# Twelve gate panels under a recurrence: seven block products in nine pieces a panel, in place of four plain halves

### What does this kernel compute?

```python
def trunk_layer(l, x, c, pos0, k_past, v_past, conv_prev, shift_prev, wkv_prev, pool_prev, P):
    ...
    x = x + 0.5 * g1 * swiglu(u, P['w_ffn_up'][l, 0], P['w_ffn_down'][l, 0])
    u = rmsnorm(x, ng[1]) * (1.0 + sc2) + sh2
    proj = u @ P['w_in'][l]
    p_conv, p_rwkv, p_pool, p_sb = jnp.split(proj, IN_SPLITS, axis=-1)
    y_a, conv_new = short_conv_mixer(p_conv, ...)
    y_b, shift_new, wkv_new = rwkv7_mixer(p_rwkv, ...)   # a recurrence over the tokens
    y_c, pool_new = pool_mixer(p_pool, ...)
    ...
    y_d = sb_attention(q, k_all, v_all, pos0, P['sb_bias'][l])
    merged = jnp.zeros_like(x)
    for i, y_i in enumerate((y_a, y_b, y_c, y_d)):
        merged = merged + jax.nn.sigmoid(u @ P['w_gate'][l, i]) * (y_i @ P['w_branch'][l, i])
    x = x + g2 * (merged @ P['w_out'][l])
    u = rmsnorm(x, ng[2]) * (1.0 + sc3) + sh3
    x = x + 0.5 * g3 * swiglu(u, P['w_ffn_up'][l, 1], P['w_ffn_down'][l, 1])
```

### What was edited?

The twelve panels take the same seven-product form. A panel is cut into nine pieces: seven products of four steps each, then two pieces of two branch products of two steps each; the pieces are placed singly or in short runs between the same RWKV steps (18 a tile, where 16 pieces of five steps stood). GpSimd makes the weight sums of each panel and the four token sums (VectorE made these for the last gates). The combining additions and the merges are placed piece by piece in VectorE's and ScalarE's order. The token sums need room: x is stored to DRAM during the input projection and loaded back before the output projection.

```diff
-FILLS = 48
+FILLS = 12
+PIECES = 9
...
+        gate_sums = x[:, :, :].rearrange("p a (b n) -> p (a b) n", n=HALF)
+        fill_sums, at = carve(7680, 4, 4, P)
+        fill_s, at = carve(at, HALF)
+        assert at <= 10760
...
+                        if stage == "in" and i == R:
+                            sp_.wait_ge(un_done.sem, un_done.upto(l, U0[1] + 16))
+                            sp_.dma_start(x_kept, x[:, :, :]).then_inc(x_saved.sem, 16)
+                        if stage == "out" and i == 2:
+                            sp_.wait_ge(x_saved.sem, x_saved.upto(l, 1))
+                            sp_.wait_ge(wi_pe.sem, wi_pe.upto(l, 7 * unit_of("gate_b", 3) + 6))
+                            sp_.dma_start(x[:, :, :], x_kept).then_inc(x_loaded.sem, 16)
...
+                    slot = panel_wait(pool, l, stage, place)
+                    sums = (fill_sums if stage == "gate" else wsum[unit % 2])[:, :, 0:n]
                     w = ring[:, slot, 0:512 * n].rearrange("p (k m) -> p k m", k=2 * n)
                     a11, a12, a21, a22 = w[:, 0:n, 0:P], w[:, n:2 * n, 0:P], w[:, 0:n, P:256], w[:, n:2 * n, P:256]
-                    if l or unit >= 2:
+                    if stage == "gate" and place:
+                        pool.wait_ge(wi_pe.sem, wi_pe.upto(l, 7 * (unit - 1) + 7))
...
+                pool.wait_ge(x_saved.sem, x_saved.upto(l, 1))
+                pool.wait_ge(up_done.sem, up_done.upto(l, U0[1] + 16))
+                pool.wait_ge(us_done.sem, us_done.upto(l, 2))
+                b11, b12, b21, b22 = u[:, 0:4, 0:HALF], u[:, 0:4, HALF:T], u[:, 4:8, 0:HALF], u[:, 4:8, HALF:T]
+                t1, t2, t3, t4 = (gate_sums[:, 4 * i:4 * i + 4, :] for i in range(4))
+                nc.gpsimd.tensor_tensor(t1, b12, b11, ALU.subtract).then_inc(g_sums.sem, 1)
+                pool.wait_ge(g_sums.sem, g_sums.upto(l, 1))
+                nc.gpsimd.tensor_tensor(t2, b22, t1, ALU.subtract).then_inc(g_sums.sem, 1)
+                nc.gpsimd.tensor_tensor(t3, b22, b12, ALU.subtract).then_inc(g_sums.sem, 1)
+                pool.wait_ge(g_sums.sem, g_sums.upto(l, 2))
+                nc.gpsimd.tensor_tensor(t4, b21, t2, ALU.subtract).then_inc(g_sums.sem, 1)
+                pool.wait_ge(pool_out.sem, pool_out.upto(l, 1))
+                for g in range(FILLS):
+                    block_sums("gate", 2 * g, unit_of("gate", g), 4)
...
-                def fill(f, a=0, b=10):
-
-                    g, c, hf = f // 4, f // 2 % 2, f % 2
-                    slots = [load_number(l, "gate", 2 * g + i) % R for i in range(2)]
-                    cols = slice(hf * HALF, hf * HALF + HALF)
-                    for j in range(a, b):
-                        gate = j < KT
-                        if j in (0, KT) and f % 4 == 0:
-                            panel(l, "gate", 2 * g + j // KT)
-                        if j == 0:
-
-                            pe_.wait_ge(fill_gate.sem, fill_gate.upto(l, f))
-                        if j == KT:
-
-                            pe_.wait_ge(fill_sum.sem, fill_sum.upto(l, f))
-                        k = j if gate else j - KT
-                        m = mm(ps[:, 4 if gate else 5, 0:HALF],
-                               ring[:, slots[not gate], k * 256 + c * P:k * 256 + c * P + P],
-                               (u if gate else y)[:, k if gate else BRANCH_ROWS[f // 16] + k, cols],
-                               start=k == 0, stop=j in (KT - 1, KT + 1))
-                        if j in (KT - 1, KT + 1):
...
+                def fill_product(g, bank, w, v, first, frees=False):
+                    for k in range(4):
+                        m = mm(ps[:, bank, 0:HALF], w(k), v(k), start=first and k == 0, stop=k == 3, skip=True)
+                        if frees and k == 0:
                             m.then_inc(part.sem, 1)
-
-                def fills(a, b):
-                    for n in range(a, b):
-                        fill(n)
+                    m.then_inc(wi_pe.sem, 1)
+
+                def piece(i):
+
+                    g, t = divmod(i, PIECES)
+                    unit = unit_of("gate", g)
+                    s, sb = (load_number(l, "gate", 2 * g + j) % R for j in range(2))
+
+                    def w(k0, m0):
+                        return lambda k: ring[:, s, (k0 + k) * 256 + m0:(k0 + k) * 256 + m0 + P]
+
+                    def tok(k0, n0):
+                        return lambda k: u[:, k0 + k, n0:n0 + HALF]
+
+                    def ws_(i):
+                        return lambda k: fill_sums[:, i, k, :]
+
+                    def ts_(i):
+                        return lambda k: gate_sum(i, k)
+
+                    def branch(bank, c, hf):
+                        for k in range(2):
+                            m = mm(ps[:, bank, 0:HALF], ring[:, sb, k * 256 + c * P:k * 256 + c * P + P],
+                                   y[:, BRANCH_ROWS[g // 4] + k, hf * HALF:hf * HALF + HALF],
+                                   start=k == 0, stop=k == 1)
+                        return m
+
+                    def vector(name, g=g):
+                        pe_.wait_ge(fill_dve.sem, fill_dve.upto(l, fill_vector(g, name)))
+
+                    def scalar(n):
+                        pe_.wait_ge(fill_act.sem, fill_act.upto(l, 5 * g + n))
+
+                    if t == 0:
+                        panel(l, "gate", 2 * g)
+                        if g:
+                            vector("B3", g - 1)
+                        fill_product(g, 4, w(0, 0), tok(0, 0), True)
+                    elif t == 1:
+                        pe_.wait_ge(w_sums.sem, w_sums.upto(l, 4 * unit + 3))
+                        pe_.wait_ge(g_sums.sem, g_sums.upto(l, 2))
+                        if g:
+                            vector("B2", g - 1)
+                        fill_product(g, 5, ws_(1), ts_(1), True)
+                    elif t == 2:
+                        scalar(1)
+                        fill_product(g, 4, w(4, 0), tok(4, 0), False)
+                    elif t == 3:
+                        pe_.wait_ge(g_sums.sem, g_sums.upto(l, 4))
+                        vector("U2")
+                        fill_product(g, 5, ws_(2), ts_(2), False)
+                    elif t == 4:
+                        scalar(2)
+                        fill_product(g, 4, ws_(0), ts_(0), True)
+                    elif t == 5:
+                        vector("U3")
+                        fill_product(g, 5, w(4, P), ts_(3), False)
+                    elif t == 6:
+                        pe_.wait_ge(w_sums.sem, w_sums.upto(l, 4 * unit + 4))
+                        vector("C22")
+                        fill_product(g, 4, ws_(3), tok(4, HALF), False, frees=True)
+                    elif t == 7:
+                        panel(l, "gate", 2 * g + 1)
+                        vector("C21")
+                        branch(5, 1, 0)
+                        vector("C12")
+                        branch(4, 0, 0).then_inc(fill_pe.sem, 1)
+                    else:
+                        vector("B0")
+                        branch(5, 0, 1)
+                        vector("B1")
+                        branch(4, 1, 1).then_inc(part.sem, 1)
...
-                fills(0, 2)
+                pieces(0, 4)
...
-                fills(2, 3)
+                pieces(4, 7)
...
-                fills(3, 4)
+                pieces(7, 9)
...
-                fills(4, 5)
+                pieces(9, 11)
...
-                fills(5, 8)
+                pieces(11, 18)
...
-                    piece(14)
-                    piece(15)
+                    fill(15)
+                    fill(16)
+                    fill(17)
...
-                    fills(45, 46) if n == 0 else fills(46, 48)
-
-                pe_.wait_ge(fill_sum.sem, fill_sum.upto(l, FILLS))
+                    pieces(100, 103) if n == 0 else pieces(103, 108)
+
+                pe_.wait_ge(fill_dve.sem, fill_dve.upto(l, fill_vector(FILLS - 1, "A3")))
...
+                        if t == 0:
+                            products(1)
+                            if g:
+                                vector("A1", g - 1)
+                            f(fill_a, ps[:, 4, 0:HALF], ACT.Copy).then_inc(fill_act.sem, 1)
+                        elif t == 2:
+                            products(3)
+                            f(fill_s, ps[:, 4, 0:HALF], ACT.Sigmoid).then_inc(fill_act.sem, 1)
+                        elif t in (4, 5, 6):
+                            name, v = (("C22", fill_c), ("C21", fill_a), ("C12", fill_b))[t - 4]
+                            vector(name)
+                            f(v, v, ACT.Sigmoid).then_inc(fill_act.sem, 1)
...
-            def fill_merge(l, f):
-
-                dst = merged[:, f // 2 % KT, f % 2 * HALF:f % 2 * HALF + HALF]
-                dve.wait_ge(part.sem, part.upto(l, PART0["gate"] + 2 * f + 2))
-                dve.wait_ge(fill_gate.sem, fill_gate.upto(l, f + 1))
-                o = dst if f < 16 else prod_d
```

(158 more changed lines are left out.)

103 lines of the change are left out of this document (52 added, 51 removed).

### Where does the old version spend its time?

The page is one execution under the profiler, slowest core; times in us unless marked ns, Lnnn a source line. Parts: engine busy times, 40 slices in busy tenths (PEclk is TensorE's granted clock), DMA queues, the critical chain, the costliest instruction groups (busy, mean ns, idle before and its releaser), DMA issues. The chain is left out here.

```text
span 3308.6 us, 42553 instructions
## 1 busy us (share of the span) xinstructions
PE 3193.8 (97%) x17648; PEld 2520.5 (76%) x17648; DVE 1168.7 (35%) x2169; ACT 469.8 (14%) x844; POOL 934.9 (28%) x869
## 2 busy tenths in 40 slices
PE   6999999989999989999989999999999999899998
PEld 4777887667777778888867778875777777788787
DVE  3222322343232463344232123323433234633432
ACT  2000003403110120000020000033031111200000
POOL 2333431430000333444323333323300003344442
PEclk9999999999999999999989999999999999999999
DMA  6444322431111222222254442233311113122221
GB/s 258 177 159 173 121 82 92 140 118 38 49 49 49 81 77 77 89 77 81 94 197 159 170 178 100 92 110 108 121 51 49 46 36 106 64 82 84 77 80 62
DMA packets 59423, 335.32 MB, mean 101 GB/s; under 512 B 10336, under 2 KB 10720, under 8 KB 26208
## 3 DMA queue, kind: packets, MB, share of 16 engines
q1 hardware_dynamic: 44352, 295.24, 24.4%
q0 software_dynamic: 12320, 33.57, 3.5%
q10 hardware_dynamic: 2560, 3.80, 0.3%
HBM read 326.55 MB, written 6.02 MB: 101 GB/s over the span
## 5 line engine op out<-in xcount | busy, mean ns | idle before, releaser
L628 PE MATMUL ps<-u,ring 128*128 128x272 f32 x4608 | 1161.7, 402 | 29.1 <-ACT u L1341 20.9
L628 PEld LDWEIGHTS ps<-u,ring 128*128 128x128 f32 x4608 | 871.5, 193 | 248.7 <-issue 59.2
L1607 DVE TENSOR_TENSOR ws<-ws,ps 128x272 f32<-128x272 f32 (+2 forms) x778 | 346.8, 451 | 1510.7 <-PE ps L628 1500.9
L597 POOL TENSOR_TENSOR masked_room<-ring 128x512 f32<-128x512 f32 (+1 forms) x76 | 95.7, 1259 | 1376.1 <-DVE pause L2277 684.5
L628 PE MATMUL ps<-y,ring 128*128 128x272 f32 x1376 | 351.9, 393 | 2.9 <-DVE proj L1607 2.9
L1341 ACT ACTIVATE ws<-ps 128x272 f32<-128x272 f32 (+1 forms) x398 | 155.1, 397 | 1365.4 <-PE ps L628 1365.1
L628 PE MATMUL ps<-y,masked_room 128*128 128x272 f32 x1296 | 319.5, 396 | 14.2 <-DVE ws L1607 11.9
L628 PE MATMUL ps<-y,ws 128*128 128x272 f32 x1296 | 315.9, 393 | 1.6 <-DVE ws L1607 1.6
L628 PEld LDWEIGHTS ps<-y,ring 128*128 128x128 f32 x1376 | 261.8, 191 | 58.4 <-DVE proj L1607 4.4
L628 PEld LDWEIGHTS ps<-y,masked_room 128*128 128x128 f32 x1296 | 247.4, 192 | 69.7 <-DVE y L1607 10.9
L628 PEld LDWEIGHTS ps<-y,ws 128*128 128x128 f32 x1296 | 245.6, 190 | 55.0 <-issue 4.8
(11 more groups left out here) (195 smaller groups left out, 2638.0 us busy)
## 6 DMA issues: line engine op xcount, KB each, us to landing
ring<-w_up SPq DMA_DIRECT2D x88, 1024.0 KB, 4.8
ring<-w_ada SPq DMA_DIRECT2D x72, 1024.0 KB, 4.8
ring<-w_down SPq DMA_DIRECT2D x32, 1024.0 KB, 4.7
ws<-cache POOLq DMA_DIRECT2D x256, 128.0 KB, 2.4
ring<-w_gate SPq DMA_DIRECT2D x32, 1024.0 KB, 4.8
ring<-w_in SPq DMA_DIRECT2D x22, 1024.0 KB, 4.8
ring<-w_down SPq DMA_DIRECT2D x16, 768.0 KB, 4.1
ring<-w_branch SPq DMA_DIRECT2D x32, 256.0 KB, 4.5
```

The source lines that it names most:

```text
L597: nc.gpsimd.tensor_tensor(sums[:, 0], a21, a22, ALU.add).then_inc(w_sums.sem, 1)
L628: return nc.tensor.matmul(out, lhsT, rhs, start=start, stop=stop, skip_group_check=skip)
L1607: return V.tensor_tensor(out, a, b, op)
```

### How fast was the old version?

| | before |
|---|---|
| median of three runs | 3307.68 us (3307.1 to 3312.76) |
| the profiled execution: time, span | 3310.3 us, 3308.6 us |
| mean granted TensorE clock | 0.983 |
| TensorE (PE) busy | 3193.8 us, 97% of the span |
| VectorE (DVE) busy | 1168.7 us, 35% |
| ScalarE (ACT) busy | 469.8 us, 14% |
| GpSimd (POOL) busy | 934.9 us, 28% |
| read from and written to HBM | 326.55 MB, 6.02 MB |

### What was predicted before the run?

TensorE was taken as the bound under RWKV, its filling work setting the stage's length. A saving of 44 us less 32 us of returning waits left 12 us gained: 3296 us, with a range of 3278 to 3312 us.

### What happened to the run time?

The kernel now needs 0.52% more time.

The changed kernel takes 3325.69 us (3324.33 to 3328.87, four runs) against 3307.66 us: a ratio of 1.0052 with a 95% interval of 1.0040 to 1.0064, so it is slower by 18 us. The profiled execution took 3324.33 us, with a span of 3322.6 us.

A forecast was written before the change was run, and what follows sets the result against it.

The forecast's parts named there:

- That TensorE bounds the stage: RWKV stage: TensorE is busy nearly throughout, and its filling work sets how long the stage lasts.
- The 42 to 47 us: RWKV gates, two layers: 96 fewer products, or 192 rows, remove 42 to 47 us, all on the path.
- The price of a row: TensorE's filling rows under RWKV: sixteen rows take 3.5 to 3.9 us.
- waits at the ends of eight tiles: Tile ends: third piece's sum behind next tile's copies and scalings, last piece behind a merge; 1.5 us each, 12 us.
- the wait behind three exponentials and one behind the scan: Preparation: a whole panel's sigmoid behind three 3.1 us exponentials, plus a wait behind the scan; 4 us a layer, 8 us.
- 12 us were forecast for both: Samples' stage adds perhaps 4 us; pieces after the group norm delay the last gates 4 us a layer, 8 us.
- The wait for the group norm's closing operations: Last panel: pieces seven to nine follow the group norm's last VectorE operation; last gates start near 1101.5, not 1097.7.
- the way to the other side: Rival: TensorE's clock falls after waits, VectorE's merges delay every second tile step; 18 us more, about 3314 us; chance 0.17.
- The transfers of x: The two transfers of x lie where the ring is full, and cost nothing.

### Why the prediction missed

**The main cause.** The change takes 96 products off TensorE, and that gain is real: the kernel before with as many products left out, in its old order, took 3269.46 us against 3308.46 us, 39 us less. The changed kernel took 3325.69 us, 18 us more than the kernel before beside it (3307.66 us), so the rest of the change gives back 57 us. In the profiled executions 53 of 54 us of this lie in the two layers' preparation, tiles, samples and group norm, and some 37 of these 53 are TensorE's idle time. In the first layer its waits for VectorE and ScalarE rise from 5.4 us in the kernel before to 25.4 us. Two causes of these waits were each taken away in part on the chip. VectorE slowed by GpSimd: with GpSimd's weight sums cut to one column for eleven of the twelve panels of a layer the kernel took 3310.78 us, some 15 us less. VectorE's program order: with its operations for the last five pieces of the last panel put ahead of the group norm's closing operations the kernel took 3314.92 us, some 12 us less (each by its ratio to the kernel before). With both it took 3298.48 us, and the two gains added.

**The bound and the gain.** That TensorE bounds the stage, and that fewer products shorten it, held. The 42 to 47 us were 39 us. The price of a row was right in its middle, though its lower end (3.5 us for sixteen) had been read from the weight loads: with as many products left out in the old order 64 rows fewer took 14.7 us off a layer's tiles, 0.23 us each or 44 us for all 192. The rest went to waits elsewhere in the stage that then came forward: 7.7 us in the first layer of that kernel for 5.4 before (in the preparation the wait for the sigmoid rose from 1.28 to 1.74 us).

**The tiles, and the step that failed.** 12 us were forecast for waits at the ends of eight tiles. Against the kernel with fewer products in the old order the tiles lost 10.8 us a layer, 21.5 us. The step that failed is the duration taken for VectorE's operations: they were priced as measured when GpSimd stood still, though the same change puts GpSimd's sums right beside them. The two scalings at a tile's end took 1.83 us for 0.76 us, and two merges 1.90 us for 0.79 us. The order of the waits was as forecast (1.43 us for the third sum, 0.53 us for the merge); with GpSimd's sums cut the first of them was 0.35 us, and the tiles 5 us a layer shorter. They then lost 5.8 us a layer, 11.7 us in all, so the contention is what the 12 us lacked. That the rest comes so near to 12 is in part luck: of the 5.8 us only 3.2 are waits, and 2.6 are longer busy time of TensorE for as many rows.

This is what the Trainium skill says on the page SBUF — State Buffer, section "Who interferes with whom": a VectorE instruction with two inputs in SBUF contends with a GpSimd instruction that reads SBUF, and one with at most one such input, outside the 2-port performance modes, does not. The traces agree: in the tiles the operations with one input in PSUM took 434 ns with GpSimd's sums and 436 ns with them cut, and the merges with both inputs in SBUF 785 and 439 ns; where a GpSimd sum ran beside them, two such merges took 1.90 to 2.92 us.

**The preparation.** 8 us were forecast, for the wait behind three exponentials and one behind the scan; the loss is 3.7 us in the first layer and 5.5 in the second. The sum was near, but in part by luck: the wait behind the exponentials, which was to grow, became shorter (0.77 us for 1.28), and the wait for the merge behind the scan cost 3.65 us. With GpSimd's sums cut that wait was 2.72 us, so most of it is order; the preparation was not shorter for it (49.9 us for 49.1), as part of it ran at a lower granted clock (0.97 for 1.00 on average).

**Samples and group norm.** 12 us were forecast for both, and 22.5 us were lost (11.2 and 11.3 us), the largest miss in microseconds. The wait for the group norm's closing operations was in the forecast, and there it is, 5.65 us; with VectorE's last five pieces put ahead of these operations the stretch was 7.8 us a layer shorter. Left out were the merges slowed by GpSimd (2.92 us for two, ahead of the last gates) and the clock: the rows behind the 5.65 us wait ran at 3.97 us for eight instead of 2.0 to 2.1 us, and the mean granted clock of this stretch is 0.86 where it was 0.92. The forecast had the clock only as the way to the other side. The Trainium skill (TensorE: Matmul & The Clock Gate, section "Part 1: The HAM clock gate") has the full clock of 2.4 GHz as what activity releases, and 1.2 GHz as the level otherwise; the rows after this wait agree, at half their pace. Not every slow row follows a wait, though: from 1040 to 1045 us the granted clock was 0.50 with TensorE busy throughout, right behind 64 rows of small products (64x64 by 64x4).

**The transfers of x.** They were forecast to cost nothing. No wait for a transfer stands among TensorE's waits in the preparation, tiles, samples and group norm; from the start of the last gates to the next layer's preparation the time is 1298.5 us, and 1297.5 us in the kernel before. This was read from the traces only and not tried by itself.

**The other side.** The way to slower was named with its two mechanisms, the clock and VectorE's merges in the tiles, and a time of 3314 us; it got a chance of 0.17. The merges' delay was thought of as queueing behind four operations, and it was their stretching under GpSimd.

Some 29 us of the 57 are not taken apart by a run. Between the profiled executions of the kernel with both edits and of the one with fewer products in the old order they are 19.6 us of TensorE's idle time and 10.0 us of longer busy time for as many rows. One of the waits still has contention in it: GpSimd's sums for the last gates were not cut, two merges beside them took 2.68 us, and TensorE waited 3.59 us ahead of the last gates. What the rest is made of stays open.

### What carries over to other kernels?

Filling work costs no more than its own time only as long as it hands nothing back: a product that needs the previous sum puts another engine's whole program order between two pieces, so write down for each piece what stands ahead of its producer in that queue, and put the producer ahead of long operations. When work moves to GpSimd, price every VectorE operation with two SBUF inputs that can fall beside it at a multiple of its quiet duration: here 2.4 times (1.83 us for 0.76) to 3.7 times (2.92 us for 0.79). To learn whether a saving was real, leave out as much work in the old order and time that.

### What did the runs show that was not expected?

Some of GpSimd's sums also took longer where they met VectorE: up to 1.83 us for sums that take 1.26 us alone. Others did not: one took 1.27 us while the two merges beside it were stretched to 1.90 us. The scan suffers too, two of them taking 3.41 us beside a GpSimd sum and 2.48 us with that sum cut to one column.
